# Two expert blocks placed into the first token tile by a row table, and the first tile's norms and value products moved into the experts' program

### Which function is being tuned?

```python
def rmsnorm(x, g):
    xf = x.astype(jnp.float32)
    y = xf * lax.rsqrt(jnp.mean(xf * xf, axis=-1, keepdims=True) + EPS)
    return (y * g.astype(jnp.float32)).astype(x.dtype)

def hierarchical_moe(h, ...):
    ...
        y = (jax.nn.silu(xb @ w_gate[e]) * (xb @ w_up[e])) @ w_down[e]
        return (y * rows_w[:, None].astype(y.dtype)).astype(tok.dtype)
    ...
    out = jnp.zeros((T, D), tok.dtype).at[row_tok].add(ys.reshape(n_rows, D))

def first_block(x, ...):
    ...
        x = x + hierarchical_moe(rmsnorm(x, norm2_g[i]), ...)
    return rmsnorm(x, final_g)

def second_block(x, norm_mix_pre, w_in, ...):
    ...
        h = rms_norm(x, norm_mix_pre[l])
        proj = h @ w_in[l]
        q, k, v, u, gates = jnp.split(proj, splits, axis=-1)
    ...
```

### What does the change do?

The experts' program now reads the first token tile back when all but the last two blocks are stored. VectorE makes a table of ones and zeros from the row numbers of each of the last two blocks (`mark_rows`), TensorE multiplies it with the block's rows in `y_rows` into `x_ps`, and VectorE adds the result to the tile (`add_rows`). The store of the last but one block waits for the first tile's read. The norms of the first two tiles, the transposes and the split of the first, and its value products are then issued in the experts' program, between the splits of the value weights; tiles two and three are read there after the last store, the other five in the next program. The norm row's transposes (`gamma_cols`, `gamma_row`) move ahead of the last expert product. The next program starts with the transposes of the second tile; the places of the later transposes among the value products are other ones, and the norms' semaphores and stats stand in a class of their own. In the diff, lines of "..." stand for what is left out.

```diff
+class TokenNorms:
...
+    def first_scalar(self, act, t, ready):
+        nc, m = self.nc, self.m
+        act.wait_ge(*ready)
+        if t:
+            act.wait_ge(self.squared[1], t)
+        nc.scalar.activation(self.squares[:], m.res[:, t, :], ACT.Square, accum_out=self.totals[t][0]).then_inc(self.squared[0], 1)
+        act.wait_ge(self.squared[0], t + 1)
+        nc.scalar.activation(self.rms[t][0], self.totals[t][0], ACT.Sqrt, bias=m.eps[:], scale=1.0 / D).then_inc(self.rms_done[0], 1)
+        act.wait_ge(self.weighted, t + 1)
+        nc.scalar.activation(self.squares[:], self.first_scaled[t][:], ACT.Square, accum_out=self.totals[t][1]) \
+            .then_inc(self.squared[1], 1)
+        act.wait_ge(self.squared[1], t + 1)
+        act.wait_ge(self.square_done, t + 1)
+        nc.scalar.activation(self.rms[t][1], self.totals[t][1], ACT.Sqrt, bias=m.eps[:], scale=self.rstd_square[t]) \
+            .then_inc(self.rms_done[1], 1)
+
+    def first_weighted(self, dve, t):
+        nc, m = self.nc, self.m
+        if t == 0:
+            dve.wait_ge(m.final_in, 16)
+        else:
+            dve.wait_ge(m.combined_rows.tile_in[t], 16)
+        nc.vector.tensor_tensor(self.first_scaled[t][:], m.res[:, t, :], m.final_row[:], ALU.mult).then_inc(self.weighted, 1)
...
+    def first_roots(self, dve, t):
+        nc = self.nc
+        dve.wait_ge(self.rms_done[0], t + 1)
+        nc.vector.reciprocal(self.rstd[t][0], self.rms[t][0]).then_inc(self.rstd_done[0], 1)
+        dve.wait_ge(self.rstd_done[0], t + 1)
+        nc.vector.scalar_tensor_tensor(out=self.rstd_square[t], in0=self.rstd[t][0], scalar=1.0 / D, in1=self.rstd[t][0],
+                                       op0=ALU.mult, op1=ALU.mult).then_inc(self.square_done, 1)
+
+    def first_kept(self, dve, t):
+        nc, m = self.nc, self.m
+        dve.wait_ge(self.weighted, t + 1)
+        nc.vector.tensor_scalar(m.res[:, t, :], self.first_scaled[t][:], self.rstd[t][0], None, ALU.mult).then_inc(self.normed, 1)
+
+    def first_turned_rows(self, dve, t):
+        nc, m = self.nc, self.m
+        dve.wait_ge(self.rms_done[1], t + 1)
+        nc.vector.reciprocal(self.rstd[t][1], self.rms[t][1]).then_inc(self.rstd_done[1], 1)
+        dve.wait_ge(self.rstd_done[1], t + 1)
+        nc.vector.tensor_tensor(self.rstd[t][1], self.rstd[t][1], self.rstd[t][0], ALU.mult).then_inc(self.both_done, 1)
+        dve.wait_ge(self.both_done, t + 1)
+        dve.wait_ge(self.normed, t + 1)
+        dve.wait_ge(self.row_ready, 1)
+        nc.vector.scalar_tensor_tensor(out=self.first_scaled[t][:], in0=self.first_scaled[t][:], scalar=self.rstd[t][1],
+                                       in1=m.gamma_row[:], op0=ALU.mult, op1=ALU.mult).then_inc(self.scaled_done, 1)
+
...
+        m.norms.first_values = ps_y[:, 0, :]
...
+        spare = taken.data[:, R - 1, :]
+        id_as_float, shifted = spare[:, 0:1], spare[:, 8:12]
+        in_tile = spare[:, 256:512].rearrange("p (s c) -> p s c", s=S)
...
+
+            for s in range(2):
+                sp.wait_ge(y_out[s], 16 * (EXPERTS // 2 - 1))
+            m.combined_rows.load(sp, 0)
...
-            for t in range(2):
+            for t in range(1, 3):
                 m.combined_rows.load(sp, t)
...
+                if b == EXPERTS - S:
+                    pool.wait_ge(m.combined_rows.tile_in[0], 16)
                 put_rows(pool, b % S, ids_of(b))
...
+            pe.wait_ge(act_done, EXPERTS)
+            pe.wait_ge(hid_done, EXPERTS)
+            pe.wait_ge(cols_done, 1)
+            for k in range(KT):
+                into = ps_gate if k < FE else ps_up
+                last = nc.tensor.transpose(into[:, k % FE * P:(k % FE + 1) * P], m.gamma_cols[:, k * P:(k + 1) * P], m.ident[:])
+            last.then_inc(row_turned, 1)
             down(EXPERTS - 1)
+
+            def first_tile(s, start, stop):
+                for half in range(2):
+                    last = nc.tensor.matmul(ps_x[:, half * FE:(half + 1) * FE, :], in_tile[:, s, :],
+                                            y[:, s, half * BANK:(half + 1) * BANK], start=start, stop=stop)
+                return last
+
+            pe.wait_ge(x_rest_done, EXPERTS)
+            for s in range(S):
+                b = EXPERTS - S + s
+                pe.wait_ge(in_tile_done, s + 1)
+                pe.wait_ge(y_left, b + 1)
+                pe.wait_ge(y_right, b + 1)
+                last = first_tile(s, s == 0, s == S - 1)
+            last.then_inc(placed_mm, 1)
...
+                first_tile(0, True, True).then_inc(placed_mm, 1)
 
             over_blocks(pe, count, over)
-            pe.wait_ge(cols_done, 1)
+            norms = m.norms
+            pe.wait_ge(norms.scaled_done, 1)
             for k in range(KT):
-                last = nc.tensor.transpose(ps_x[:, k, :], m.gamma_cols[:, k * P:(k + 1) * P], m.ident[:])
-            last.then_inc(row_turned, 1)
+                last = nc.tensor.transpose(ps_x[:, k, :], norms.first_scaled[0][:, k * P:(k + 1) * P], m.ident[:])
+            last.then_inc(norms.turned, 1)
+            pe.wait_ge(norms.out_done, 1)
...
+            act.wait_ge(row_turned, 1)
+            nc.scalar.activation(m.gamma_row[:, 0:BANK], ps_gate[:], ACT.Copy)
+            nc.scalar.activation(m.gamma_row[:, BANK:D], ps_up[:], ACT.Copy).then_inc(row_kept, 1)
             y_half(EXPERTS - 1)
...
             over_blocks(act, count, over)
             nc.scalar.activation(root[:], m.eps[:], ACT.Sqrt)
-            for n in range(KT // 2):
+            act.wait_ge(row_kept, 1)
+            act.sem_inc(m.norms.row_ready, 1)
+            for n in range(2):
                 m.value_ring.high(act, n, 0, first=True)
-            act.wait_ge(row_turned, 1)
-            nc.scalar.activation(m.gamma_row[:].rearrange("p (k c) -> p k c", k=KT), ps_x[:], ACT.Copy)
+            m.norms.first_scalar(act, 0, (rows_added, count + 1))
+            for n in range(2, KT // 2):
+                m.value_ring.high(act, n, 0, first=True)
+            act.wait_ge(m.norms.turned, 1)
+            nc.scalar.activation(m.second_blocks.tile(m.second_blocks.high_part, 0), ps_x[:].rearrange("p (q k) c -> p q k c", q=2),
+                                 ACT.Copy).then_inc(m.norms.hT_high_done, 1)
+            m.norms.first_scalar(act, 1, (m.combined_rows.tile_in[1], 16))
...
+            def mark_rows(s, ids, n):
+
+                nc.vector.tensor_copy(id_as_float, ids).then_inc(id_done, 1)
+                dve.wait_ge(id_done, n + 1)
+                nc.vector.scalar_tensor_tensor(out=shifted, in0=m.router.idx[0:CAP, 1, 0:4], scalar=-float(EXPERTS),
+                                               in1=id_as_float.to_broadcast([CAP, 4]), op0=ALU.mult, op1=ALU.add) \
+                    .then_inc(shift_done, 1)
+                dve.wait_ge(shift_done, n + 1)
+                nc.vector.tensor_tensor(in_tile[:, s, :].rearrange("p (j c) -> p j c", j=4),
+                                        shifted.unsqueeze(2).to_broadcast([CAP, 4, EXPERTS]),
+                                        m.router.idx[0:CAP, 1, :].unsqueeze(1).to_broadcast([CAP, 4, EXPERTS]), ALU.is_equal) \
+                    .then_inc(in_tile_done, 1)
+
+            def add_rows():
+                nc.vector.tensor_tensor(m.res[:, 0, :].rearrange("p (k c) -> p k c", k=KT),
+                                        m.res[:, 0, :].rearrange("p (k c) -> p k c", k=KT), ps_x[:], ALU.add) \
+                    .then_inc(rows_added, 1)
 
...
                     if b + 1 < EXPERTS:
                         x_in(b + 1)
+                    else:
+                        dve.wait_ge(weights.rest_done, out_at(EXPERTS - 2, 0) + 1)
+                        at, _ = COLS["norm_mix_pre_2"]
+                        nc.vector.tensor_copy(m.gamma_cols[:].rearrange("p (k c) -> p k c", k=KT),
+                                              m.params[:, at:at + KT].unsqueeze(2).to_broadcast([P, KT, P])).then_inc(cols_done, 1)
...
+            dve.wait_ge(x_turned, EXPERTS)
+            for s in range(S):
+                mark_rows(s, ids_of(EXPERTS - S + s), s)
             y_half(EXPERTS - 1)
+            dve.wait_ge(m.combined_rows.tile_in[0], 16)
+            dve.wait_ge(placed_mm, 1)
+            add_rows()
...
             over_blocks(dve, count, over)
-            at, _ = COLS["norm_mix_pre_2"]
-            nc.vector.tensor_copy(m.gamma_cols[:].rearrange("p (k c) -> p k c", k=KT),
-                                  m.params[:, at:at + KT].unsqueeze(2).to_broadcast([P, KT, P])).then_inc(cols_done, 1)
-            for n in range(KT // 2):
+            dve.wait_ge(rows_added, count + 1)
+            m.norms.first_weighted(dve, 0)
+            m.norms.first_roots(dve, 0)
+            m.norms.first_kept(dve, 0)
+            m.norms.first_turned_rows(dve, 0)
+            for n in range(2):
                 m.value_ring.rest(dve, n, 0)
+            dve.wait_ge(m.norms.hT_high_done, 1)
```

(124 more changed lines are left out.)

9 lines of the change are left out of this document (6 added, 3 removed).

### What did one profiled run look like?

The page is one execution under the profiler, slowest core; times in us unless marked ns, Lnnn a source line. Parts: engine busy times, 40 slices in busy tenths (PEclk is TensorE's granted clock), DMA queues, the critical chain, the costliest instruction groups (busy, mean ns, idle before and its releaser), DMA issues. The chain is left out here.

```text
span 2425.5 us, 28709 instructions
## 1 busy us (share of the span) xinstructions
PE 2309.6 (95%) x10892; PEld 1757.3 (72%) x10892; DVE 1759.6 (73%) x1970; ACT 1141.9 (47%) x1413; POOL 394.4 (16%) x276
## 2 busy tenths in 40 slices
PE   7999999959999999996999999999989999998998
PEld 6777566836666666665878886677868888887887
DVE  5552587368999998887874445745689999887877
ACT  4221123227777777776534436812354443433434
POOL 3110100011222322221030001300023323310000
PEclk8999999969999999998999999999989999999999
DMA  5112033369999999996423324042212322317784
GB/s 171 48 44 73 18 119 139 134 237 337 379 372 372 367 362 372 367 351 225 145 96 113 131 72 154 2 174 104 79 52 87 96 78 87 94 46 248 233 290 157
DMA packets 212721, 426.00 MB, mean 176 GB/s; under 512 B 19478, under 2 KB 124950, under 8 KB 196200
## 3 DMA queue, kind: packets, MB, share of 16 engines
q1 hardware_dynamic: 203368, 407.35, 47.0%
q0 software_dynamic: 9216, 16.81, 3.0%
HBM read 373.48 MB, written 59.76 MB: 179 GB/s over the span
## 5 line engine op out<-in xcount | busy, mean ns | idle before, releaser
L143 PE MATMUL up_ps<-blocks_high,up_operand_high 128*128 128x512 f32 x616 | 240.9, 391 | 3.3 <-PEq L3324 3.3
L145 PE MATMUL up_ps<-blocks_high,up_operand_rest 128*128 128x512 f32 x616 | 240.6, 391 | 0.0
L1524 DVE TENSOR_TENSOR expert_rest<-expert_early_raw,expert_high 128x2048 fp32r<-128x2048 f32 x75 | 170.7, 2290 | 22.6 <-ACT expert_high L1518 21.8
L1961 POOL DMA_INDIRECT mixed_residual<-y_rows,row_ids x32 | 104.1, 3254 | 425.0 <-DVE y_rows L1904 425.0
L1518 ACT ACTIVATE expert_high<-expert_early_raw 128x2048 fp32r<-128x2048 f32 x75 | 143.3, 1913 | 25.3 <-DMA expert_early_raw<-in_w_up_dram 9.8
L1524 DVE TENSOR_TENSOR expert_rest<-expert_raw,expert_high 128x2048 fp32r<-128x2048 f32 x60 | 136.4, 2290 | 21.8 <-ACT expert_high L1518 21.4
L3790 DVE TENSOR_TENSOR up_operand_rest<-res,up_operand_high 128x512 fp32r<-128x512 f32 x152 | 141.7, 943 | 3.4 <-ACT up_operand_high L3746 3.4
L1524 DVE TENSOR_TENSOR expert_rest<-res,expert_high 128x2048 fp32r<-128x2048 f32 x57 | 129.6, 2290 | 18.0 <-ACT expert_high L1518 17.7
L2812 DVE TENSOR_TENSOR second_op_rest<-res,second_op_high 128x512 fp32r<-128x512 f32 x98 | 74.3, 761 | 94.0 <-ACT second_op_high L2620 94.0
L144 PE MATMUL up_ps<-plain_blocks_rest,up_operand_high 128*128 128x512 f32 x352 | 137.9, 392 | 0.0
L143 PEld LDWEIGHTS up_ps<-blocks_high,up_operand_high 128*128 128x128 f32 x616 | 116.3, 189 | 27.9 <-issue 3.6
(11 more groups left out here) (504 smaller groups left out, 6097.7 us busy)
## 6 DMA issues: line engine op xcount, KB each, us to landing
expert_early_raw<-in_w_gate_dram SPq DMA_DIRECT2D x27, 1024.0 KB, 24.8
expert_early_raw<-in_w_up_dram SPq DMA_DIRECT2D x24, 1024.0 KB, 23.0
expert_early_raw<-in_w_down_dram SPq DMA_DIRECT2D x24, 1024.0 KB, 25.1
expert_raw<-in_w_down_dram SPq DMA_DIRECT2D x22, 1024.0 KB, 24.0
res<-in_w_up_dram SPq DMA_DIRECT2D x88, 256.0 KB, 3.9
expert_raw<-in_w_up_dram SPq DMA_DIRECT2D x21, 1024.0 KB, 24.3
res<-in_w_gate_dram SPq DMA_DIRECT2D x20, 1024.0 KB, 25.3
res<-gated_products SPq DMA_DIRECT2D x77, 256.0 KB, 3.0
```

Of the source, the lines that this page charges most:

```text
L143: nc.tensor.matmul(out, w_high, x_high, start=start, stop=False, skip_group_check=goes_on)
L145: return nc.tensor.matmul(out, w_rest, x_high, start=False, stop=stop, skip_group_check=goes_on)
L1524: self.nc.vector.tensor_tensor(self.rest_part[:, s, :], self.raw[n % RAW_SLOTS], self.high_part[:, s, :].bitcast(F32), ALU.subtract).then_ ...
L1961: pool.indirect_dma_start(m.mixed_dram, bass.IndirectOffsetOnAxis(ap=ids, axis=0), y[:, s, :], None, bounds_check=SEQ - 1, oob_is_err=Fals ...
```

### How fast was the old version?

| what | us |
|---|---|
| median of 3 runs | 2430.58 |
| profiled execution, its time | 2427.47 |
| profiled execution, its span | 2425.5 |
| TensorE busy in the span | 2309.6 (95%) |
| VectorE busy | 1759.6 (73%) |
| ScalarE busy | 1141.9 (47%) |
| stretch 1117 to 1137 us: TensorE, VectorE, ScalarE busy | 3.03, 13.01, 12.94 |
| stretch 1137 to 1200 us: TensorE, VectorE, ScalarE busy | 61.71, 55.50, 40.12 |
| granted TensorE clock in the two stretches, as a share of full speed | 0.59, 0.97 |

### Faster or slower?

The edit hardly moved the run time (+0.42%).

The changed kernel is slower: 2438.5 us, the median of 7 runs (2435.77 to 2447.4), against 2430.45 us for the kernel before, also 7 runs (2426.89 to 2432.58). The ratio is 1.0042, with a 95% interval of 1.0026 to 1.0057. Its profiled execution took 2435.77 us, with a span of 2433.9 us, 8.4 us longer than the span before.

The account below looks back on a forecast made before the run. VectorE's 23 us chain was taken to bound the pair products; starting 4 to 4.5 us later, it would cancel the first tile's 8 us gain and make the kernel slower: 2434.5 us, range 2429 to 2439.5.

Parts of the forecast that it names:

- the first tile's head start: First token tile behind the experts: whole near 1121.4 us, value products near 1130.9, 8 us earlier; little reaches the end.
- 4.5 us of norms: Tile three's squares and final norm and tile two's rest, after VectorE scales tile two about 1137.3: some 4.5 us.
- VectorE sets the next stage: Pair products wait for VectorE, which works almost without gap from 1172.46 to 1195.6 us; its 23 us chain starts later.
- the last tile's turn: Among the value products: moved from the middle of the fifth to the sixth, from 1169.05 to near 1173.5 us.
- 1.5 us of waits: Allowance for waits between the second tile's value products at 1142.5 and the last tile's turn: about 1.5 us.
- VectorE's shift: VectorE's 23 us chain ahead of the pair products starts 4 to 4.5 us later; first-tile gain lost in their wait.
- The chances: Whole kernel: 0.12 faster by over 0.2%, 0.48 within 0.2%, 0.40 slower.
- the later start of the second tile's products: Start of the next program: second tile's value products near 1142.5 us, not before 1139.

### Why was the prediction right about the way and wrong about the size?

**The main cause.** The last of the eight token tiles is turned (transposed by TensorE) one value product later. VectorE's chain of block sums needs all eight tiles, so it starts later, and TensorE stands still for it ahead of the third pair product, the first that takes these sums: 5.95 us instead of 1.05. Behind the wait the granted clock is half for a while, which costs another 1.4 to 2.7 us. Moving that one transpose group in the kernel before made the same 5.95 us wait and half clock behind it, and cost 4.8 us between the medians (2434.39 against 2429.57 us) and 6.1 by the ratio, 1.0025 (1.0015 to 1.0035). So the late turn alone is enough for more than half of the loss, which is 8 us between the medians and 10 by the ratio. The way back shows less. With the last two tiles turned earlier in the changed kernel, the wait was 1.05 us again, and the stretch from the last expert product to the end went from 1317.7 to 1312.1 us, where the kernel before took 1309.2; but the median only went from 2438.5 to 2437.1 us. That the late turn is the whole of the loss is not shown.

**Right: what becomes of the first tile's head start.** The prediction had the first tile complete at about 1121.4 us and its value products near 1130.9 us, 8 us earlier than before; the tile was complete at 1121.36, with 3.60 us for the matmuls that place its rows (the prediction's own estimate was 3.5), and the value products started at 1130.43. It put the second tile's at 1142.5; they started at 1142.18. That last hit is partly luck: an end of the experts' program at 1137.3 us and 4.5 us of norms behind it make 1141.8, and no row gave the 4.5. In the trace the next program begins at 1137.97, 4.2 us ahead of them. The 8.4 us shrank to 1.8 us, and in a second traced execution to 0.4 us, by the first pair product, as TensorE now stops 3.15 us for the second tile's rest part, which VectorE makes behind the third tile's norm, and the second tile's transposes stand between the value products.

**Right: VectorE sets the next stage.** The prediction had the last tile's turn near 1173.5 us (it came at 1172.77; of the 1.5 us of waits ahead of it, for which no row stood, the trace has 0.9) and VectorE's chain 4 to 4.5 us later. It came 3.7 us later by the trace's clock, 3.7 also from the last expert product. From VectorE's rest of the last tile to the third pair product it is 23.9 us in the changed kernel and 24.5 before, so TensorE follows VectorE there in both. From the turn to the third pair product it is 26.0 us in each of the four traces with the late turn, in one of them with matmuls put into the wait, and 26.7 in each of the four with the turn in its old place. So the wait is set by the turn's place in TensorE's order: one value product (5.4 us) less stands between the two, and TensorE waits 4.9 us more, whether it is ahead or not.

**Wrong: that the loss ends with VectorE's shift.** The step that failed is the last one, where the shift of VectorE's chain became the whole change of the time. It gave 3.9 us (2434.5 from 2430.58); measured were 8 us between the medians, and 10 by the ratio 1.0042 (1.0026 to 1.0057). The shift itself was sized well: the third pair product came 3.1 us later in one traced execution and 4.5 in another, counted from the last expert product. Two terms were missing. The first is the clock behind the wait: the first seven matmuls ran 0.43 us apart instead of 0.23 in one execution and the first thirteen in another, which cost 1.4 us and 2.7. With 21 matmuls put into the wait, the same matmuls ran 0.23 us apart at once, and the thirteenth started 2.86 us behind the first instead of 4.27. The second is what comes later: 3.9 us in one traced execution (2.2 of it with another stretch at half clock, behind 1.95 us of idle time at the last projection instead of 1.35) and 1.2 in another. Why the later stages lose more was not tried by itself. The chances leaned the wrong way too: the kernel is slower by 0.42%, and the prediction gave a change within 0.2% more (0.48) than a slower kernel (0.40).

**Not seen ahead: a second break in TensorE's work.** Before, the value products ran on from the first tile to the last. Now TensorE stops between the first and the second tile's, with a wait of 3.15 us at the end, and there the granted clock went to half again in three of four traced executions of kernels that left this break open. The prediction had the later start of the second tile's products, but no price for the clock. With the break filled the clock stayed full. Of the changed kernel's own two traced executions only one shows this fall, and both took 1317.7 us behind the last expert product, so it is no needed part of the loss; what it does is delay the value products.

**What stays open.** With the turns put back and the break filled by 12 matmuls the kernel took 2435.81 us, ratio 1.0024 (1.0014 to 1.0034): about 4 of the 10 us came back, and with the turns alone put back 1.5 (2437.1 us, ratio 1.0036). In the trace with the break filled 3.2 us remain behind the last expert product: 1.5 up to the third pair product, just what the last tile's normed rows came later (54.2 us behind the last expert product, 52.7 before), and 1.7 in later stages. What makes those rows late was not tried by itself; in this execution the first tile's norms began late too, behind a wait for value weights. The rest of the difference between the two traces lies ahead of that mark (1121.08 us against 1116.26). The kernel before reached it at 1120.23 us with only the experts' PSUM tiles moved one bank on, and lost no time by that (ratio 0.9995), so an execution can be that late without the change; whether the change makes it so more often is not settled. The late turn and the clock behind it explain the larger part of the changed kernel's trace, not all of the measured time.

### What carries over to other kernels?

Work that is brought forward on one engine is worth only what the next meeting point with the other engines lets through: here VectorE's chain was the limit before, by 1.05 us, and nothing in the change made it start earlier: the last tile's normed rows were complete at 1168.57 us in the changed kernel and at 1168.99 before. With the turn in its old place, it is these rows that the chain waits for. When pieces are set in a new order, the one to watch is the last piece that another engine needs in full, not the first; look for it in the timeline of that engine, where the idle time ahead of its last input went from 1.11 to 5.11 us. The Trainium skill ("Perfetto Trace Analysis", section "Optimization Strategy") says that the most contended engine may change between regimes of a kernel; the trace agrees: TensorE is busy 95% of the span of the kernel before, but in the changed kernel, from the last tile's rest to the third pair product, VectorE is busy 23.68 of 23.89 us and TensorE 17.95.

### What did the runs show of the hardware?

From their first product to their last the 32 expert blocks took 577.6 to 581.7 us in eight traces, with kernels built on either version at both ends of that range, so whole times differ by several us whatever the change does; a common mark in the trace takes that out. The first 22 steps from block to block took 17.6 or 17.7 us in all eight, and the rest of them 17.0 to 21.9, so the difference lies in the last blocks. And one kernel's break of TensorE, 3.15 us of wait each time, left the clock full in one execution and at half for 6.8 us in the next.
